# y's left half summed behind uc's second part, ua whole in front of ub, and the home under y open to uc's pieces

### What is the reference?

```python
h = rms_norm(x, norm_mix_w[i])
qa, ka, va, z, xbc, dt_raw, qs, ks_, vs, gate_logits = split_cols(h @ w_in[i])
oa = swa_sink_attention(...)
ob = ssd_mixer(z, xbc, dt_raw, ...)      # conv, silu, scan, * silu(z), grouped RMSNorm
oc = stick_breaking_attention(...)
ua = oa @ wo[:a_end]
ub = ob @ wo[a_end:b_end]
uc = oc @ wo[b_end:]
merged = gates[:, :, 0] * ua + gates[:, :, 1] * ub + gates[:, :, 2] * uc
x = x + merged @ w_merge[i]
h = rms_norm(x, norm_ffn_w[i])
x = x + jnp.square(jax.nn.relu(h @ w_ff1[i])) @ w_ff2[i]
```

### Which lines change?

The step `y_sum` 0 comes behind uc's second part in place of in front of its first. `Y_BEGUN`, which counts the main products ahead of that step, so grows from 36 to 38: VectorE's sum waits for two products more, and the home at 192 KiB is open to pieces whose last use is one of those two (uc's pieces). ua's two parts both come before ub's first product; `x_turn` 7 stands between them. `y_turn` 0, `y_products` 3 and `y_sum` 1 follow ua's second part, and `y_turn` 1 and `y_norm` stand between ub's two first products.

```diff
-         ("drain", xs[6]), ("conv", xs[6]), ("silu", 8), ("x_half", (xs[7], 1)), ("drain", xs[7]), ("y_sum", 0))
+         ("drain", xs[6]), ("conv", xs[6]), ("silu", 8), ("x_half", (xs[7], 1)), ("drain", xs[7]))
     own(uc, 0, ("x_turn", 6), ("conv", xs[7]), ("silu", 9))
-    own(uc, 1, ("y_turn", 0))
+    own(uc, 1, ("y_sum", 0))
+    own(ua, 0, ("x_turn", 7))
     drain(uc)
-    own(ua, 0)
+    own(ua, 1, ("y_turn", 0), ("y_products", 3), ("y_sum", 1))
     used = rows("w_out", W_ROW["ub"], 0, (0, 2, 1, 3))
     ub = [tile("ub", j, used) for j in range(2)]
-    own(ub[0], 0, ("x_turn", 7))
-    own(ub[1], 0, ("y_products", 3), ("y_sum", 1))
-    own(ua, 1, ("y_turn", 1), ("y_norm", 0))
+    own(ub[0], 0, ("y_turn", 1), ("y_norm", 0))
     drain(ua)
+    own(ub[1], 0)
     own(ub[0], 1)
     drain(ub[0])
     own(ub[1], 1, ("m_turn", 0))
```

### What does the profiler show before the change?

One profiled execution on the slowest core, in us unless ns is written; L12 is line 12 of the kernel. 1 busy time (PEld: TensorE's weight loads), 2 busy tenths in 40 slices (PEclk: granted clock), 3 DMA queues, 4 the chain that ended last, 5 costly groups with the idle time before them and its releaser, 6 DMA issues.

```text
span 284.2 us, 3605 instructions; the slowest of 8 cores (280.2 to 284.2 us)
## 1 busy us (share of the span) xinstructions
PE 259.3 (91%) x1449; PEld 156.6 (55%) x1449; DVE 128.2 (45%) x229; ACT 86.7 (31%) x124; POOL 16.9 (6%) x40
## 2 busy tenths in 40 slices
PE   0479999999999999999999999999899999999871
PEld 0358756376558666568858887735463333333220
DVE  0796544133635977455867686093721000100002
ACT  1554443104584966554252422020110001000001
POOL 2000154000010104000000000000100000000000
PEclk9999999999999999999999999999999999999997
DMA  6999964999998766799999985689999999999971
GB/s 136 302 334 326 334 226 104 269 296 317 347 322 296 289 223 250 286 309 327 348 325 303 354 309 204 249 300 319 291 322 336 341 334 341 327 344 331 352 268 37
DMA packets 13751, 82.63 MB, mean 291 GB/s; under 512 B 1544, under 2 KB 2856, under 8 KB 4520
## 3 DMA queue, kind: packets, MB, share of 16 engines
q1 hardware_dynamic: 13656, 82.28, 87.6%
q10 hardware_dynamic: 80, 0.13, 0.1%
HBM read 81.75 MB, written 0.66 MB: 290 GB/s over the span
## 4 chain that ended last, share of the span: by engine, by line
PE 61%; issue 28%; DMA 3%; DVE 3%; ACT 2%; POOL 1%; SPq 0%; POOLq 0%; ACTq 0%
PE pj L1200 26%; PE pj L1188 13%; PE pj L1271 7%; DMA raw<-head 3%; PE pj L1216 2%; PE mx L1415 2%; PE mx L1424 1%; PE mx L1188 1%; PE mx L1344 1%; DVE xsT L825 1%; PE mx L1374 1%; PE mx L1356 1%; PE mx L1296 1%; PE mx L1406 1%; POOL stat L614 1%
## 5 line engine op out<-in xcount | busy, mean ns | idle before, releaser
L1200 PE MATMUL pj<-hH,w_hi 128*128 128x512 f32 x112 | 45.1, 403 | 0.0
L1200 PE MATMUL pj<-hH,w_lo 128*128 128x512 f32 x112 | 43.8, 391 | 0.0
L1200 PE MATMUL pj<-hL,w_hi 128*128 128x512 f32 x112 | 43.6, 390 | 0.0
L1188 PE MATMUL pj<-raw,hown 128*64 128x512 f32 x160 | 36.5, 598 | 0.0
L1188 PE MATMUL mx<-raw,fT 128*64 128x512 f32 x128 | 29.3, 598 | 2.6 <-DMA raw<-weights 2.6
L846 DVE TENSOR_TENSOR w_lo<-raw,w_hi 128x1024 fp32r<-128x1024 f32 x22 | 26.3, 1232 | 10.5 <-ACT w_hi L678 10.5
L1188 PE MATMUL pj<-raw,h2T 128*64 128x512 f32 x128 | 28.5, 595 | 0.6 <-issue 0.6
L825 DVE SCALAR_TENSOR_TENSOR xsT<-tok,cols,xsT 128x509 f32<-128x509 f32 (+2 forms) x30 | 22.5, 751 | 9.3 <-ACT xsT L664 8.5
L1200 PEld LDWEIGHTS pj<-hH,w_hi 128*128 128x128 f32 x112 | 21.0, 188 | 7.5 <-issue 3.6
L678 ACT ACTIVATE w_hi<-raw 128x1024 fp32r<-128x1024 f32 x22 | 22.1, 1049 | 5.2 <-DMA raw<-weights 3.4
L1200 PEld LDWEIGHTS pj<-hH,w_lo 128*128 128x128 f32 x112 | 21.0, 188 | 4.6
(11 more groups left out here) (252 smaller groups left out, 312.7 us busy)
## 6 DMA issues: line engine op xcount, KB each, us to landing
raw<-weights SPq DMA_DIRECT2D x72, 1024.0 KB, 15.5
xin<-head SPq DMA_DIRECT2D x4, 512.0 KB, 11.6
raw<-head SPq DMA_DIRECT2D x4, 512.0 KB, 10.5
raw<-weights SPq DMA_DIRECT2D x2, 512.0 KB, 31.4
rel_rows<-frow SPq DMA_DIRECT2D x1, 384.0 KB
tbias<-rel_rows SPq DMA_DIRECT2D x2, 128.0 KB, 8.3
x_own<-x_own SPq DMA_DIRECT2D x2, 128.0 KB, 8.8
wrow<-final_norm_w SPq DMA_DIRECT2D x2, 128.0 KB, 8.9
```

The costliest lines, as they stand in the source:

```text
L1188: m = pe.matmul(dst[OWN * h:OWN * h + OWN, first:first + cols.stop - cols.start], tokens(k), w, start=begins, stop=ends, skip_group_check= ...
L1200: m = pe.matmul(dst, w[:, kk, cols], h[:, kk, :], start=kk == 0 and x == 0, stop=kk == KT - 1 and x == 2)
```

### How fast was the old version?

| | before |
|---|---|
| time, median of 3 runs | 285.45 us (284.64 to 285.47) |
| the profiled execution's own time | 285.93 us |
| its span, slowest core (all cores) | 284.2 us (280.2 to 284.2) |
| PE busy | 259.3 us (91%) |
| DVE busy | 128.2 us (45%) |
| ACT busy | 86.7 us (31%) |
| HBM read | 81.75 MB, 290 GB/s over the span |
| DMA queue of the weights | 87.6% of 16 engines' span |
| loader in front of a weight load, 120 to 240 us: waits for PE's window products (pj) | 36.6 us in 4 waits |

### What was predicted before the run?

The prediction took the weight stream to bound the end: 285.45 us less 2.4 us of DMA waits and 0.3 us on TensorE gives 282.75 us. Likeliest 282.8 us, range 281.7 to 284.6.

### Faster or slower?

Run time went down by 1.0%.

The changed kernel takes 282.46 us (281.94 to 282.85, 4 runs), beside 285.46 us for the kernel before in the same job: a ratio of 0.9895, 95% interval 0.9872 to 0.9919, so 3.0 us or 1.05% faster. The cores' spans are 278.0 to 280.2 us; before they were 280.2 to 284.2 us. Some executions of these kernels take 7 to 8% longer, with the cores of one die at a lower granted clock, and every ratio and interval in this document is of the other executions alone, while the times are medians of all.

The account below looks back on a forecast made before the run.

Parts of the forecast that it names:

- the end is paced by the weight stream, with 2.4 us to take away: Last three groups of ff2 products wait 2.58 us together for DMA; 2.4 us of waits were forecast to go.
- what the stream gains beyond the waits brings nothing: Ahead of the last ff2 products TensorE is nearly gapless, so stream gains beyond 2.58 us bring nothing unless its path shortens.
- the idle stretch takes one more piece: From 170 to 184 us DMA idles about 5.8 us; one more piece fetched there shortens the later stream by 3.1 us.
- TensorE gains 0.3 us: On TensorE, a filled gap of 0.56 us less a possible new wait of some 0.3 us: net 0.3 us.
- The new wait at the turn of the last channels: This turn may wait some 0.3 us for its convolution, now right behind ua's first product.
- the gap of 0.56 us: TensorE gap at the turn of y's right half, to be filled by ub's second left product.
- The two terms: Waits for DMA that go, 2.4 us, and TensorE's net gain, 0.3 us, both taken off 285.45 us.
- the queue would just last while the loader waits for the y products: Loader's 9.3 us wait before the final rows: y products about 1.5 us sooner, shorter queue just lasts; 0 to 1 us off.
- where the danger lay: VectorE sums y's left half early, the chain slips over 2 us, loader's wait ends later: 286.8 us; chance of slower 0.04.

### Why was the prediction right?

The forecast was 282.8 us in a range of 281.7 to 284.6; the kernel takes 282.46 us. The main cause of the 3.0 us is that one weight piece more (1.05 MB) is fetched while DMA would have stood idle, in the home under y, and that this lead lasts to the end, so that TensorE's waits for weights in the last products fall from 1.75 us to 0.20 us in the mean of the cores, and from 2.58 us to none on the slowest. With the new order of steps, but the home kept closed to uc's pieces, the kernel takes 0.9993 of the time before (0.9972 to 1.0014). With the home opened in the old order, and the loader's wait for the last y products put two pieces later in its list of loads, it takes 0.9891.

**That the end is paced by the weight stream, with 2.4 us to take away.** Right. Before, core 7, the slowest, waited 1.13, 0.79 and 0.66 us for weights at its last products, and these took 13.94 us; after, the slowest core runs the same 48 products in 10.78 us without a wait. So the term was even a little small: 3.16 us went there, and not 2.4. That what the stream gains beyond the waits brings nothing was right as well: the changed kernel with 1 MB less to load takes 0.9886 of the time before, which can't be told from its 0.9895. The Trainium skill's page "DMA: Bandwidth & Descriptors" puts, under Specifications, the limit of HBM for one core at about 358 GB/s. The stretch from 250 to 265 us, with 332 to 352 GB/s at a DMA share of 0.98 to 1.01 on the cores of both kernels, agrees with such a bound; windows of 3 to 4 us scatter too widely to say anything on it, and reach 387 GB/s in the mean of the cores (from 208 to 212 us, new order alone).

**That the idle stretch takes one more piece.** Right in size: by 184 us the stream has brought 20.20 MB in place of 19.15 MB, counted from 121 us in the mean of the cores. The place was read from one core and was a little off. The forecast named 170 to 184 us; in the mean of the cores, the DMA share rises from 0.70 to 0.93 from 163 to 170 us, from 0.67 to 0.81 from 170 to 177 us, and hardly at all from 177 to 184 us (0.71 and 0.72).

**That TensorE gains 0.3 us.** Too small: the stretch from uc's first product to the first turn of `merged` is 0.70 us shorter. The new wait at the turn of the last channels was forecast as 0.3 us and is 0.52 us, but more closed than the gap of 0.56 us, with which ub's three later products became one group. The gap of 0.46 us ahead of ub's first product closed too. Before, VectorE took over y's turned left half, which ub's products read, only at 192.63 us, since it was at the convolution of the last channels until 192.52 us; now the convolution is done first and it does so right behind the turn (195.05 us, 195.52 us). These three make 0.50 us of the 0.70 us; the rest is not put down to anything.

The two terms were thus both small, 2.4 us for 3.16 and 0.3 us for 0.70, and that their sum still lies within 0.3 us of the measured time is in part luck: they were read against a profiled execution on its slowest core, and the two profiled executions are 4.0 us apart where the medians are 3.0 us apart. In the mean of the cores, the stretch behind the turn of `merged` fell by 1.95 us.

**That the queue would just last while the loader waits for the y products, for which 0 to 1 us was taken off.** It did, and the forecast saw where the danger lay, but not how much hung on it. The loader issues its pieces in order and stands 8.0 us at this wait after the change, 9.3 us before; how many pieces lie ahead of it is fixed. With the home opened in the old order of steps, the queue ran dry behind 201 us (DMA share 0.77 for 3 us in the mean of the cores, 0.52 on the slowest), half or more of the lead was lost (1.01 MB at 188 us, 0.47 MB at 204 us, 0.29 MB at 260 us), and the kernel gained only 1.2 us (0.9959). With the changed kernel's own order, but the loader held back until ub's first product was done, the time was 0.9939 in place of 0.9895, 1.3 us more by the middle values; the two intervals (0.9915 to 0.9964, and 0.9872 to 0.9919) touch only at their ends. So the new order is worth little by itself (0.2 us, within the noise). Its part in the result is that the last y products come 1.8 us sooner and the loader goes on before the queue is empty. In the old order with the loader's wait merely moved two pieces later, the kernel took 282.61 us, 0.9891 of before: there the same gain came with every step of TensorE in its old place, and only VectorE's sum of y's left half moved.

**What stays open.** In that last kernel TensorE's path keeps its 0.7 us more, and yet its time can't be told from the changed kernel's; its interval reaches 0.4% to either side. The traces show part of the reason: behind the turn of `merged` it takes 68.49 us to the last product in the mean of the cores, where the changed kernel, with its remaining waits, takes 68.82 us. How much the 0.7 us is worth once the stream no longer binds was not measured. Nor was it settled why loading only half of each of two pieces (1 MB less in all) brought the kernel before only 1.3 us: the stream moved fewer bytes per second where these halves came, and the run doesn't tell why.

### What carries over to other kernels?

When a stream of weights paces the end, look for the stretch in which it stood idle, however long before, and ask which buffer was free then and closed only by the order of steps; a piece fetched there is worth up to its transfer time at the end (3.1 us here), and no more than what the engine really waits. Then follow the lead to the end: a loader that issues in order and waits for something in the middle turns a lead into an empty queue, if the pieces ahead of the wait don't last it out. Shortening the work that ends the wait, or putting the wait some pieces later, keeps the lead, and the second left TensorE's path as it was here (19.88 us from uc's first product to the turn of `merged`).

### What did the hardware show that was not expected?

Two changes that were worth 0.2 us (the new order) and 1.2 us (the home opened) alone were worth 3.0 us together, and 1.3 us of that hang on how soon the loader gets past a wait in the middle of its list. With the home opened in the old order, the DMA share fell between 201 and 204 us to 0.52 and the rate to 136 GB/s on the slowest core (0.77 and 200 GB/s in the mean), while the homes of the next pieces were already free: those that uc's second and ua's first product had read were free from 192.3 us on, and the loader stood at its wait until 198.49 us.
